# Splitting the value slabs of the second FFN's up projection into float32r halves

## The chip, the cores and the metric

The kernel runs on all 8 cores of one Trainium2 chip. Each core computes 64 of the 512 output frames on its own, from a window of frames that ends with them, and there is no exchange between cores. The metric is the device time in microseconds (us) of the slowest core. A profiled execution also gives the span from the first to the last instruction of each core.

## The reference, cut to what matters

The model has two layers: a Mamba-2 mixer with a ConvFFN, then sliding-window attention with a second ConvFFN. The change lies in the up projection of the second ConvFFN, of which half the columns are gates and half are values:

```python
D_MODEL, D_FF, FFN_CONV = 1024, 2816, 3

def conv_ffn(h, up, conv_w, conv_b, down):
    u = causal_dwconv(h @ up, conv_w, conv_b)
    gate, val = jnp.split(u, 2, axis=-1)
    return (jax.nn.silu(gate) * val) @ down

ffn = conv_ffn(rmsnorm(h, f_norm_pre[i]), f_up[i], f_conv_w[i], f_conv_b[i], f_down[i])
h = h + rmsnorm(ffn, f_norm_post[i])
```

## The kernel before

Every core keeps channels on the 128 partitions and frames along the free axis. In the second FFN it needs 66 frames (64 and two of history, `NQ`). All large weights come as slabs of 128 by 1024 float32 numbers (512 KB), 216 in all. SyncE alone issues their loads, in order, into 22 places of SBUF (`raw` 8, `more` 5, `further` 9, in `PLACES`); the load of a slab waits for the slab that held its place before.

The up projection of the second FFN is slabs `U1` to `U1`+43, in eleven rounds of four: two gate slabs, then two value slabs. A slab is eight weight blocks of 128 by 128, one for each tile `c` of 128 input channels. Round 0 runs apart (line L628), on other inputs. Rounds 1 to 10 are one line, L651: for each slab eight matmuls in float32, each of which TensorE runs as two passes (two weight loads, two MATMUL records). The moving operand `hs1` has 66 frames, filled with zeros to 128 columns. So a round is 64 passes, and the ten rounds are 640.

Behind each round VectorE (DVE) scales the four results out of PSUM into `u1` (L1487), multiplies gate by value of the round before (`f1_product`, L1471) and, once ScalarE (ACT) has made the first tap of the convolution (four instructions, L1019), adds the other two taps (eight, L1498). ACT then applies SiLU (L1023). PSUM banks 0 to 2 take turns, so TensorE waits for the `u1` of three rounds back. The down projection (L657) follows, with eight transposes (L671) of the residual among its matmuls.

In the first layer the kernel has a form that it does not use here: a weight slab is copied by ACT to float32r (the high half, L699 and L925), DVE subtracts that from the slab (the low half, L213 and L1315), and TensorE multiplies in float32r, one pass for each matmul: high weights by high and low data, low weights by high data (L228 to L230, and L477, L478). The order of the work is written out by hand for every engine; each engine runs its list in order and waits on semaphores.

Of the kernel before, what the change touches and what calls it, by code (L numbers as in the profile page):

```python
# [12 lines left out]
P = 128  # L13
# [52 lines left out]
VALUE_BANKS = ((5, 6), (2, 3))  # L66
MIX_BANKS = (0, 1)
APART_BANKS = (0, 3)

MORE0 = OUT0 + RING  # L70
FURTHER0 = KV0 + RING + MORE
# [22 lines left out]
def split_order(n):  # L94

    return n // GROUP_SLABS * 3 + n % GROUP_SLABS if n < N_IN and n % GROUP_SLABS < 3 else None


class Core:
# [24 lines left out]
def mid(ap, n):  # L124

    p, f = ap.shape
    return ap.rearrange("p (o f) -> p o f", o=1).to_broadcast([p, n, f])
# [8 lines left out]
def sp_program(k, sp):  # L136
    def slab(n):
        place, before, _ = PLACES[n]
        if before is not None and split_order(before) is not None:
            sp.wait_ge(*k.lo_ready(before))  # L140
        elif before is not None:
            sp.wait_ge(k.slab_used, before + 1)
        elif n == MORE0:
            sp.wait_ge(k.slab_used, N_IN)
        elif n == FURTHER0:
            sp.wait_ge(k.slab_used, KV0)
        sp.dma_start(k.raw[place], k.d_slabs[n * P:(n + 1) * P, :]).then_inc(k.raw_loaded[place], 16)

    def x_tiles(*tiles):
        for c in tiles:  # L150
            sp.dma_start(k.h[:, c, :], k.d_x[c, :, :]).then_inc(k.x_loaded[c], 16)

    sp.dma_start(k.par[:, 0:KT], k.d_par[:, 0:KT]).then_inc(k.scales_loaded, 16)
    x_tiles(0)
    sp.dma_start(k.wdt[:, :], k.d_wdt).then_inc(k.wdt_loaded, 16)
    slab(0)
    x_tiles(1, 2)
    slab(1)
    x_tiles(3, 4)
    slab(2)  # L160
    x_tiles(5, 6, 7)
    sp.dma_start(k.par[:, KT:N_COLS], k.d_par[:, KT:N_COLS]).then_inc(k.par_loaded, 16)
    sp.dma_start(k.hpar[:, :], k.d_hpar).then_inc(k.small_loaded, 16)
    sp.dma_start(k.dtmask[:, :], k.d_dtmask).then_inc(k.small_loaded, 16)
    for half in range(2):
        rows = slice(64 * half, 64 * half + 64)
        sp.dma_start(k.dskip[rows, :], k.d_dskip[half:half + 1, :].to_broadcast([64, 16])).then_inc(k.small_loaded, 16)
    for n in range(3, U0):
        slab(n)
    sp.dma_start(k.nsink[:, :], k.d_sinks.to_broadcast([NQ, 16])).then_inc(k.late_loaded, 16)  # L170
    sp.dma_start(k.amask[:, :], k.d_amask).then_inc(k.late_loaded, 16)
    sp.dma_start(k.colmask[:, :], k.d_colmask.to_broadcast([P, NQ])).then_inc(k.late_loaded, 16)
    sp.dma_start(k.rows[:, :], k.d_rows.to_broadcast([OUT, DM])).then_inc(k.late_loaded, 16)
    for n in range(U0, N_SLABS):
        slab(n)
    for half in range(2):
        sp.wait_ge(k.final_done, half + 1)
        t = slice(half * 512, (half + 1) * 512)
        sp.dma_start(k.d_out[:, t], k.down[:, half, :]).then_inc(k.stored, 16)
    sp.wait_ge(k.stored, 32)  # L180
# [37 lines left out]
def pe_program(k, pe):  # L218
# [19 lines left out]
    def slab_ready(n):  # L238
        if split_order(n) is not None:
            pe.wait_ge(*k.lo_ready(n))  # L240
        else:
            place, _, held = PLACES[n]
            pe.wait_ge(k.raw_loaded[place], 16 * held)

    def weights(n, c, w=P):
        return k.raw[PLACES[n][0]][:, c * w:(c + 1) * w]
# [394 lines left out]
    sum_squares(k.h1sq_done, 0, 4)  # L641
    sum_squares(k.h1sq_done, 1, 4)
    pe.wait_ge(k.hs1_done, 2)
    for ct in range(1, CT1):
        if ct >= 3:
            pe.wait_ge(k.u1_done, ct - 2)
        for i in range(4):
            n = U1 + 4 * ct + i
            slab_ready(n)
            for c in range(KT):  # L650
                last = pe.matmul(ps[:, ct % 3, i * P:(i + 1) * P], weights(n, c), k.hs1[:, c, :], start=(c == 0), stop=(c == KT - 1))  # L651
            last.then_inc(k.slab_used, 1)

    def down_pair(p, ct):

# [10 lines left out]
        slab_ready(D1 + 2 * p + 1)  # L666

    for p in range((FT - LATE) // 2):
        if p == 2:
            for c in range(KT):  # L670
                last = pe.transpose(ps[0:OUT, 6 + c // 4, (c % 4) * P:(c % 4 + 1) * P], k.h1[:, c, 2:NQ], k.ident[:, :])  # L671
            last.then_inc(k.residual_ready, 1)
        pair_ready(p)
        for ct in range(2):
            down_pair(p, ct)
# [12 lines left out]
def act_program(k, act):  # L688
# [308 lines left out]
    probs_by_keys(3)  # L997
    o_copy(1)


    for half in range(2):
        act.wait_ge(k.mixt_done, half + 1)
        act.activation(k.sqs[:, 4 * half:4 * half + 4, 0:NQ], k.mixt[:, 4 * half:4 * half + 4, :], ACT.Square).then_inc(k.osq_done, 1)
    act.wait_ge(k.sq1_summed, 1)
    rsqrt(k.rpost1[:, :], ps[:, 7, 0:NQ]).then_inc(k.rcol_done, 1)
    for half in range(2):
        act.wait_ge(k.h1_done, half + 1)
        act.activation(k.sqs[:, 4 * half:4 * half + 4, 0:NQ], k.h1[:, 4 * half:4 * half + 4, :], ACT.Square).then_inc(k.h1sq_done, 1)
    act.wait_ge(k.sq1_summed, 2)
    rsqrt(k.rpre1[:, :], ps[:, 4, 0:NQ]).then_inc(k.rcol_done, 1)  # L1010

    for ct in range(CT1):
        q = ct % 2
        act.wait_ge(k.u1_done, ct + 1)
        if ct >= 2:
            act.wait_ge(k.f1_prod_done, ct - 1)
        for i in range(4):
            tile = 2 * ct + i % 2 + (i // 2) * FT
            last = act.activation(k.cv1[q][:, i, :], k.u1[q][:, i, 2:NQ], ACT.Identity,  # L1019
                                  bias=col(k, "f_convb", 2 * FT + tile), scale=col(k, "f_conv", (3 + 2) * 2 * FT + tile))  # L1020
        last.then_inc(k.f1tap0_done, 1)
        act.wait_ge(k.conv1_done, ct + 1)
        act.activation(k.cv1[q][:, 0:2, :], k.cv1[q][:, 0:2, :], ACT.Silu).then_inc(k.f1silu_done, 1)  # L1023
    act.preload_act_table_set(EXP_SET)

    def low_half(half):
# [20 lines left out]
def dve_program(k, dve):  # L1047
# [387 lines left out]
    for half, t in enumerate(halves):  # L1435
        own.done(dve.tensor_tensor(k.mixa[:, t, :], o_half(0, half), by_tile("b_o", 0, half), ALU.add))
    own.wait()
    for half, t in enumerate(halves):
        if half == 0:
            dve.wait_ge(k.half_ready, 1)  # L1440
        else:
            dve.wait_ge(k.slab_used, U1)
        dve.tensor_tensor(k.mixt[:, t, :], o_half(1, half), k.mixa[:, t, :], ALU.add).then_inc(k.mixt_done, 1)
        dve.wait_ge(k.mixt_done, half + 1)
        bf = k.bf[:, 4 * half:4 * half + 4].rearrange("p (i o) -> p i o", o=1).to_broadcast([P, 4, NQ])
        dve.tensor_tensor(k.apart[:, t, NQ:2 * NQ], k.mixt[:, t, :], bf, ALU.mult).then_inc(k.apart_done, 1)
# [9 lines left out]
    for half, t in enumerate(halves):  # L1456
        own.wait()
        dve.tensor_tensor(k.h1[:, t, :], k.mixw[:, t, :], k.h[:, t, Q0T:SEQ], ALU.add).then_inc(k.h1_done, 1)
        if half == 0:
            weigh(halves[1])  # L1460
        dve.wait_ge(k.h1_done, half + 1)
        dve.tensor_tensor(k.hs1[:, t, 0:NQ], k.h1[:, t, :], by_tile("f_pre", KT, half), ALU.mult).then_inc(k.hs1_done, 1)
    dve.wait_ge(k.rcol_done, 2)
    own.link(dve.tensor_tensor(k.rpre1[:, :], k.rpre1[:, :], k.colmask[:, :], ALU.mult))
    own.link(dve.tensor_tensor(k.rboth[:, :], k.rpre1[:, :], k.rpost1[:, :], ALU.mult))
# [10 lines left out]
    for ct in range(CT1):  # L1476
# [7 lines left out]
            own.wait()  # L1484
            dve.tensor_tensor(k.u1[q][:, :, :], k.u1[q][:, :, :], k.mixa[:, 0:4, :], ALU.add).then_inc(k.u1_done, 1)
        else:
            dve.tensor_tensor(k.u1[q][:, :, :], ps[:, ct % 3, :].rearrange("p (i q) -> p i q", i=4)[:, :, 0:NQ],  # L1487
                              mid(k.rpre1[:, :], 4), ALU.mult).then_inc(k.u1_done, 1)
        if ct:
            f1_product(ct - 1)  # L1490
        dve.wait_ge(k.u1_done, ct + 1)
        dve.wait_ge(k.f1tap0_done, ct + 1)
        for s in (1, 2):
            if s == 2:
                own.wait()
            for i in range(4):
# [4 lines left out]
                if s == 1:  # L1501
                    own.done(ins)
        ins.then_inc(k.conv1_done, 1)
    f1_product(CT1 - 1)

    for half in range(2):
# [16 lines left out]
def trunk(nc, d_x, d_slabs, d_wdt, d_par, d_hpar, d_dskip, d_sinks, d_rows, d_dtmask, d_amask, d_colmask, d_out):  # L1523
# [5 lines left out]
    with ExitStack() as ctx:  # L1529
# [17 lines left out]
        with ExitStack() as st:  # L1547
# [46 lines left out]
            with ExitStack() as s1:  # L1594
# [11 lines left out]
                with ExitStack() as s2:  # L1606
# [1 line left out]
                    k.rpost1, k.rpre1 = sb(s2, "rpost1", [P, NQ]), sb(s2, "rpre1", [P, NQ])  # L1608
                    k.f1 = sb(s2, "f1", [P, FT, OUT])
                    k.u1, k.cv1 = two(s2, "u1", [P, 4, NQ]), two(s2, "cv1", [P, 4, OUT])  # L1610
                    k.lowd, k.down = sb(s2, "lowd", [OUT, 2, 512]), sb(s2, "down", [OUT, 2, 512])
                    k.outw, k.junk = sb(s2, "outw", [OUT, 2, 512]), sb(s2, "junk", [OUT, 2, 512])
                    k.ss, k.rcol = sb(s2, "ss", [OUT, 3]), sb(s2, "rcol", [OUT, 1])

        k.ps = ctx.enter_context(nc.psum_tensor("ps", [P, 8, 512], F32))
        def sems(*names):
# [35 lines left out]
            "h1_done", "hs1_done", "h1sq_done", "u1_done", "f1tap0_done", "conv1_done", "f1silu_done", "f1_prod_done")  # L1652
        k.down_ready, k.lowd_done, k.down_done, k.residual_ready, k.ss_done, k.ss_added, k.final_done = sems(
            "down_ready", "lowd_done", "down_done", "residual_ready", "ss_done", "ss_added", "final_done")
        k.raw_loaded = [ctx.enter_context(nc.semaphore(f"raw_loaded{s}")) for s in range(RING + MORE + FURTHER)]
        k.ptb_done = [ctx.enter_context(nc.semaphore(f"ptb_done{i}")) for i in range(2)]
        k.cs_loaded = [ctx.enter_context(nc.semaphore(f"cs_loaded{i}")) for i in range(2)]
# [99 lines left out]
```

## Time and profile before

| | before |
|---|---|
| median of 3 runs | 647.29 us (647.06 to 647.31) |
| the profiled execution | 646.32 us |
| its span, slowest core (core 2) | 644.6 us (other cores from 642.9) |
| PE busy, of the span | 98% |
| PE weight loads busy | 89% |
| DVE busy | 55% |
| ACT busy | 43% |
| chain that ended last, share of line L651 | 11% |

Busy means that an instruction of the engine was in flight. Matmuls overlap, so a PE that is busy all the time is not at its peak: what one matmul costs is read from how far apart the starts are, or from the chain of work, which gives each piece only the time until the next one takes over. "PEclk" is the granted TensorE clock, 1.00 for 2.4 GHz and 0.50 for 1.2 GHz.

### The profile page before, as it was taken

What the parts mean: (1) busy time and instruction counts of PE and PEld (TensorE: products, weight loads), DVE (VectorE), ACT (ScalarE), POOL (GpSimd) and SP (SyncE); (2) the same over time, 40 slices, a digit from 0 to 9 for tenths busy, and PEclk for the clock granted to TensorE, in tenths of its full rate; (3) what the DMA queues carried; (4) which work ended last, traced back from release to release, by engine and by line L of the source; (5) the groups of instructions that cost most, each with busy time, mean ns of one, the idle gap of its engine ahead of it and who ended that gap; (6) DMA issues with size and microseconds to landing.
All of it is one profiled execution on the core that took longest, in us unless ns stands there. A gap on an engine that the chain in (4) does not pass through costs nothing.

```text
span 644.6 us, 10332 instructions; the slowest of 8 cores (642.9 to 644.6 us)
## 1 busy us (share of the span) xinstructions
PE 629.1 (98%) x4047; PEld 575.6 (89%) x4047; DVE 355.7 (55%) x795; ACT 280.0 (43%) x606; POOL 10.0 (2%) x23
## 2 busy tenths in 40 slices
PE   6999999999999999999999999999999999999995
PEld 5798889888898989899999999999999889999951
DVE  3778876869686866400555544575563733423322
ACT  4658656564747364201533332444463431322321
POOL 0000000000000000000200000000002000000000
PEclk9999999999999999999999999999999999999999
DMA  8835526162433333485376666677769919999840
GB/s 238 284 116 149 163 88 190 52 196 65 164 98 132 99 130 117 148 295 186 105 260 202 207 199 199 198 209 230 229 205 323 339 46 305 299 303 290 296 163 16
DMA packets 38090, 121.41 MB, mean 188 GB/s; under 512 B 4536, under 2 KB 9050, under 8 KB 38042
## 3 DMA queue, kind: packets, MB, share of 16 engines
q1 hardware_dynamic: 33674, 116.49, 56.4%
q10 hardware_dynamic: 4368, 4.26, 2.7%
q8 instruction: 32, 0.52, 0.4%
q14 instruction: 16, 0.13, 0.1%
HBM read 120.43 MB, written 0.31 MB: 187 GB/s over the span
## 4 chain that ended last, share of the span: by engine, by line
PE 90%; DVE 4%; ACT 2%; DMA 1%; issue 1%; SPq 0%; DVEq 0%
PE ps L466 18%; PE ps L651 11%; PE ps L236 9%; PE ps L230 6%; PE ps L228 6%; PE ps L229 6%; PE ps L477 5%; PE ps L408 4%; PE ps L657 3%; PE ps L478 2%; PE ps L578 2%; PE ps L506 2%; PE ps L499 2%; DMA raw<-in_slabs 1%; PE ps L332 1%; PE ps L314 1%
## 5 line engine op out<-in xcount | busy, mean ns | idle before, releaser
L228 PE MATMUL ps<-hs,whi 128*128 128x512 f32 x192 | 77.9, 406 | 0.0
L466 PE MATMUL ps<-hs,raw 128*128 128x194 f32 x464 | 77.6, 328 | 0.2
L466 PEld LDWEIGHTS ps<-hs,raw 128*128 128x128 f32 x464 | 76.4, 189 | 0.7 <-ACT hs L910 0.6
L230 PE MATMUL ps<-hs,wlo 128*128 128x512 f32 x192 | 75.1, 391 | 0.0
L229 PE MATMUL ps<-hs,whi 128*128 128x512 f32 x192 | 74.9, 390 | 0.0
L1102 DVE SCALAR_TENSOR_TENSOR cacc<-xbc,par,cacc 128x511 f32<-128x511 f32 (+3 forms) x96 | 63.9, 666 | 6.2 <-ACT cacc L765 3.9
L236 PE MATMUL ps<-hw,raw 128*128 128x194 f32 (+1 forms) x384 | 65.8, 328 | 0.0
L236 PEld LDWEIGHTS ps<-hw,raw 128*128 128x128 f32 x384 | 64.0, 189 | 0.6
L477 PE MATMUL ps<-f,dhi 128*128 128x384 f32 x176 | 50.5, 360 | 0.2 <-DVE dlo L1315 0.2
L938 ACT ACTIVATE cv<-u,par 128x192 f32<-128x192 f32 x44 | 21.7, 540 | 53.0 <-DVE u L1321 53.0
L478 PE MATMUL ps<-f,dlo 128*128 128x192 f32 x176 | 44.1, 250 | 0.0
L228 PEld LDWEIGHTS ps<-hs,whi 128*128 128x128 f32 x192 | 36.1, 188 | 7.9 <-issue 0.2
L230 PEld LDWEIGHTS ps<-hs,wlo 128*128 128x128 f32 x192 | 36.0, 188 | 7.8
L229 PEld LDWEIGHTS ps<-hs,whi 128*128 128x128 f32 x192 | 36.1, 188 | 7.4 <-issue 0.2
L466 PE MATMUL ps<-hs,more 128*128 128x194 f32 x240 | 40.0, 327 | 0.0
L466 PEld LDWEIGHTS ps<-hs,more 128*128 128x128 f32 x240 | 39.6, 189 | 0.0
L1332 DVE SCALAR_TENSOR_TENSOR cv<-u,par,cv 128x192 f32<-128x192 f32 x88 | 31.8, 415 | 9.6 <-ACT cv L938 9.6
L765 ACT ACTIVATE cacc<-xbc,par 128x512 f32<-128x512 f32 (+1 forms) x32 | 23.9, 747 | 28.9 <-DVE xbc L1091 15.4
L213 DVE TENSOR_TENSOR wlo<-raw,whi 128x1024 fp32r<-128x1024 f32 x24 | 29.3, 1220 | 12.2 <-ACT whi L699 12.2
L478 PEld LDWEIGHTS ps<-f,dlo 128*128 128x128 f32 x176 | 33.6, 191 | 0.0
L477 PEld LDWEIGHTS ps<-f,dhi 128*128 128x128 f32 x176 | 33.0, 188 | 0.4 <-issue 0.4
L1321 DVE TENSOR_TENSOR u<-ps,rpre 128x388 f32<-128x388 f32 x22 | 12.4, 562 | 35.6 <-PE ps L466 29.9
(241 smaller groups left out, 1043.8 us busy)
## 6 DMA issues: line engine op xcount, KB each, us to landing
raw<-in_slabs SPq DMA_DIRECT2D x132, 512.0 KB, 5.6
more<-in_slabs SPq DMA_DIRECT2D x50, 512.0 KB, 5.0
further<-in_slabs SPq DMA_DIRECT2D x34, 512.0 KB, 6.4
csb<-cs_scratch ACTq DMA_DIRECT2D x8, 514.0 KB, 5.0
h<-in_x SPq DMA_DIRECT2D x8, 256.0 KB, 9.2
par<-in_par SPq DMA_DIRECT2D x1, 306.0 KB, 10.4
rows<-in_rows SPq DMA_DIRECT2D x1, 256.0 KB
out<-down SPq DMA_DIRECT2D x2, 128.0 KB, 2.3
```

The costliest lines, as they stand in the source:

```text
L213: eng.tensor_tensor(k.wlo[i % HALVES][:, :], k.raw[PLACES[n][0]], k.whi[i % HALVES][:, :], ALU.subtract).then_inc(k.lo_ready(n)[0], 1)
L228: pe.matmul(ps[:, bank, :], wh, k.hs[:, c, 0, :], start=(c == 0), stop=False)
L229: pe.matmul(ps[:, bank, :], wh, k.hs[:, c, 1, :], start=False, stop=False)
L230: return pe.matmul(ps[:, bank, :], wl, k.hs[:, c, 0, :], start=False, stop=(c == KT - 1))
L236: return pe.matmul(ps[:, bank, 0:src.shape[1]], weights(n, c), src, start=(c == 0), stop=(c == KT - 1))
L408: last = pe.matmul(ps[:, m, 0:width], weights(n, m), src, start=False, stop=False)
L466: up = lambda n, c, bank: pe.matmul(ps[:, bank, 0:NU], weights(n, c), k.hs0[:, c, :], start=(c == 0), stop=(c == KT - 1))
L477: pe.matmul(ps[:, m, 0:2 * NV], wh, k.f0[:, kk, :, :].rearrange("p s t -> p (s t)"), start=start, stop=False)
L478: return pe.matmul(ps[:, m, 0:NV], wl, k.f0[:, kk, 0, :], start=False, stop=stop)
L651: last = pe.matmul(ps[:, ct % 3, i * P:(i + 1) * P], weights(n, c), k.hs1[:, c, :], start=(c == 0), stop=(c == KT - 1))
L1102: ins = dve.scalar_tensor_tensor(out=dst, in0=src, scalar=col(k, "a_conv", (3 - s) * 32 + tile), in1=dst, op0=ALU.mult, op1=ALU.add)
L1332: ins = dve.scalar_tensor_tensor(out=k.cv[q][:, v, :], in0=k.u[q][:, v, 2 - s:NU - s], scalar=w, in1=k.cv[q][:, v, :], op0=ALU.mult, op1=A ...
```

## The change

In rounds 1 to 10 the two gate slabs stay as they were. The two value slabs are split: ACT copies each to float32r (`w1hi`), DVE subtracts (`w1lo`), with four pairs of buffers. The frames are split once into `h12`, 66 high columns and 66 low columns side by side. For each weight block TensorE then runs one float32r matmul of the high weights by all 132 columns and one of the low weights by the 66 high columns, in place of the two passes by 128 columns. DVE adds the low columns' product in two more instructions for each round. Each round uses two PSUM banks, from 6, 0 and 2 on. SyncE reloads the place of a split slab once its low half is made, instead of once TensorE has used it. The transposes of the residual come two steps later in the down projection.

```diff
--- before.py
+++ after.py
@@ -66,6 +66,8 @@
+UP_BANKS = (6, 0, 2)
+UP_HALVES = 4
...
+def up1_split(n):
+
+    ct, i = (n - U1) // 4, (n - U1) % 4
+    return 2 * (ct - 1) + i - 2 if U1 <= n < D1 and ct and i >= 2 else None
...
@@ -138,6 +146,8 @@
             sp.wait_ge(*k.lo_ready(before))
+        elif before is not None and up1_split(before) is not None:
+            sp.wait_ge(k.w1lo_done, up1_split(before) + 1)
         elif before is not None:
...
@@ -238,6 +248,8 @@
+        elif up1_split(n) is not None:
+            pe.wait_ge(k.w1lo_done, up1_split(n) + 1)
         else:
...
@@ -641,15 +653,37 @@
+    def up1_native(n, out):
+
+        slab_ready(n)
+        for c in range(KT):
+            last = pe.matmul(out, weights(n, c), k.hs1[:, c, :], start=(c == 0), stop=(c == KT - 1))
+        last.then_inc(k.slab_used, 1)
+
+    def up1_halves(n, bank, at):
+
+        slab_ready(n)
+        s = up1_split(n) % UP_HALVES
+        for c in range(KT):
+            wh, wl = (w[s][:, c * P:(c + 1) * P] for w in (k.w1hi, k.w1lo))
+            end = c == KT - 1
+            if not end:
+                pe.matmul(ps[:, bank, at:at + 2 * NQ], wh, k.h12[:, c, :], start=(c == 0), stop=False)
+            pe.matmul(ps[:, bank, at:at + NQ], wl, k.h12[:, c, 0:NQ], start=False, stop=False)
+            if end:
+                last = pe.matmul(ps[:, bank, at:at + 2 * NQ], wh, k.h12[:, c, :], start=False, stop=True)
+        last.then_inc(k.slab_used, 1)
+
     for ct in range(1, CT1):
-        if ct >= 3:
-            pe.wait_ge(k.u1_done, ct - 2)
-        for i in range(4):
-            n = U1 + 4 * ct + i
-            slab_ready(n)
-            for c in range(KT):
-                last = pe.matmul(ps[:, ct % 3, i * P:(i + 1) * P], weights(n, c), k.hs1[:, c, :], start=(c == 0), stop=(c == KT - 1))
-            last.then_inc(k.slab_used, 1)
+        if ct >= 2:
+            pe.wait_ge(k.u1_done, max(1, ct - 2))
+        bank = UP_BANKS[(ct - 1) % 3]
+        for i in range(2):
+            up1_native(U1 + 4 * ct + i, ps[:, bank, i * 2 * NQ:i * 2 * NQ + P])
+        if ct == 1:
+            pe.wait_ge(k.h12_done, 2)
+        for i in range(2):
+            up1_halves(U1 + 4 * ct + 2 + i, bank + 1, i * 2 * NQ)
...
     for p in range((FT - LATE) // 2):
-        if p == 2:
+        if p == 4:
+            pe.wait_ge(k.u1_done, CT1)
...
@@ -997,7 +1032,17 @@
+    def up1_high(ct, i):
+        n = U1 + 4 * ct + 2 + i
+        s = up1_split(n)
+        if s >= UP_HALVES:
+            act.wait_ge(k.slab_used, n - 4 * UP_HALVES // 2 + 1)
+        place, _, held = PLACES[n]
+        act.wait_ge(k.raw_loaded[place], 16 * held)
+        act.activation(k.w1hi[s % UP_HALVES][:, :], k.raw[place], ACT.Copy).then_inc(k.w1hi_done, 1)
+
+    up1_high(1, 0)
+    up1_high(1, 1)
...
@@ -1006,6 +1051,8 @@
+    act.wait_ge(k.hs1_done, 2)
+    act.activation(k.h12[:, :, 0:NQ], k.hs1[:, :, 0:NQ], ACT.Copy).then_inc(k.h12_done, 1)
     act.wait_ge(k.sq1_summed, 2)
...
@@ -1019,8 +1066,12 @@
         last.then_inc(k.f1tap0_done, 1)
+        if ct + 2 < CT1:
+            up1_high(ct + 2, 0)
         act.wait_ge(k.conv1_done, ct + 1)
         act.activation(k.cv1[q][:, 0:2, :], k.cv1[q][:, 0:2, :], ACT.Silu).then_inc(k.f1silu_done, 1)
+        if ct + 2 < CT1:
+            up1_high(ct + 2, 1)
...
@@ -1435,6 +1486,14 @@
+    def up1_low(ct, i):
+        n = U1 + 4 * ct + 2 + i
+        s = up1_split(n)
+        dve.wait_ge(k.w1hi_done, s + 1)
+        dve.tensor_tensor(k.w1lo[s % UP_HALVES][:, :], k.raw[PLACES[n][0]], k.w1hi[s % UP_HALVES][:, :], ALU.subtract).then_inc(k.w1lo_done, 1)
+
+    up1_low(1, 0)
...
@@ -1460,6 +1519,10 @@
+    dve.wait_ge(k.h12_done, 1)
+    dve.wait_ge(k.hs1_done, 2)
+    dve.tensor_tensor(k.h12[:, :, NQ:2 * NQ], k.hs1[:, :, 0:NQ], k.h12[:, :, 0:NQ], ALU.subtract).then_inc(k.h12_done, 1)
+    up1_low(1, 1)
...
@@ -1484,10 +1547,16 @@
-            dve.tensor_tensor(k.u1[q][:, :, :], ps[:, ct % 3, :].rearrange("p (i q) -> p i q", i=4)[:, :, 0:NQ],
-                              mid(k.rpre1[:, :], 4), ALU.mult).then_inc(k.u1_done, 1)
+            bank = UP_BANKS[(ct - 1) % 3]
+            src = ps[:, bank:bank + 2, 0:4 * NQ].rearrange("p b (i q) -> p b i q", i=2)
+            both = k.rpre1[:, :].rearrange("p (b i q) -> p b i q", b=1, i=1).to_broadcast([P, 2, 2, NQ])
+            own.done(dve.tensor_tensor(k.u1[q][:, :, :].rearrange("p (b i) q -> p b i q", b=2), src[:, :, :, 0:NQ], both, ALU.mult))
+            own.link(dve.tensor_tensor(k.mixa[:, 0:2, :], src[:, 1, :, NQ:2 * NQ], mid(k.rpre1[:, :], 2), ALU.mult))
+            dve.tensor_tensor(k.u1[q][:, 2:4, :], k.u1[q][:, 2:4, :], k.mixa[:, 0:2, :], ALU.add).then_inc(k.u1_done, 1)
         if ct:
             f1_product(ct - 1)
+        if 0 < ct < CT1 - 1:
+            up1_low(ct + 1, 1)
...
@@ -1501,6 +1570,8 @@
         ins.then_inc(k.conv1_done, 1)
+        if ct + 2 < CT1:
+            up1_low(ct + 2, 0)
```

On TensorE, at the start of round 1 (the hardware's order; `hs` is the frames, `raw` and `more` the slabs' places, and a name in brackets a semaphore that the instruction waits for), the list of before reads:

```order
L617 MATMUL ps<-sqs,ones 128x66 x3
L651 MATMUL ps<-hs,raw 128x128 [waits raw_loaded6,hs1_done]
L651 MATMUL ps<-hs,raw 128x128 x7
L651 MATMUL ps<-hs,raw 128x128 [waits raw_loaded7]
L651 MATMUL ps<-hs,raw 128x128 x7
L651 MATMUL ps<-hs,more 128x128 [waits raw_loaded8]
L651 MATMUL ps<-hs,more 128x128 x7
L651 MATMUL ps<-hs,more 128x128 [waits raw_loaded9]
```

and the list of the change, at the same place (`w1hi` and `w1lo` are the halves of the weights, `h` stands for `h12`):

```order
L660 MATMUL ps<-hs,raw 128x128 [waits raw_loaded6,hs1_done]
L660 MATMUL ps<-hs,raw 128x128 x7
L660 MATMUL ps<-hs,raw 128x128 [waits raw_loaded7]
L660 MATMUL ps<-hs,raw 128x128 x7
L671 MATMUL ps<-h,w1hi 128x132 [waits w1lo_done,h12_done]
L672 MATMUL ps<-h,w1lo 128x66
```

The two gate slabs stay, and the third slab's wait is for DVE's low half instead of a load; a row of before without halves is two passes, a row with halves is one.

On DVE, from the end of round 1's work to round 2's, the list of the change reads:

```order
L1494 TENSOR_TENSOR w1lo<-more,w1hi 128x1024 [waits w1hi_done]
L1553 TENSOR_TENSOR u<-ps,rpre 128x264 [waits slab_used]
L1554 TENSOR_TENSOR mixa<-ps,rpre 128x132
L1555 TENSOR_TENSOR u<-u,mixa 128x132 [waits dve_own]
L1534 TENSOR_TENSOR f<-cv 128x128 [waits f1silu_done,conv1_done]
L1494 TENSOR_TENSOR w1lo<-raw,w1hi 128x1024 [waits w1hi_done]
L1567 SCALAR_TENSOR_TENSOR cv<-u,par,cv 128x64 [waits f1tap0_done,u1_done]
L1567 SCALAR_TENSOR_TENSOR cv<-u,par,cv 128x64 x3
```

Of these the two rows of `w1lo`, the `mixa` row and the `u<-u,mixa` row are new; the second `w1lo` stands where DVE waited for ACT's first taps.

On ACT, around the same rounds of the change:

```order
L1066 ACTIVATE cv<-u,par 128x64 [waits u1_done]
L1066 ACTIVATE cv<-u,par 128x64 x3
L1042 ACTIVATE w1hi<-more 128x1024 [waits raw_loaded12]
L1072 ACT_TABLE_LOAD
L1072 ACTIVATE cv<-cv 128x128 [waits conv1_done]
L1042 ACTIVATE w1hi<-raw 128x1024 [waits raw_loaded0]
```

The two `w1hi` rows are new, one ahead of SiLU and one behind it; they make the halves of a round that comes two rounds later. The table load was there before.

## Rows read from the trace of the kernel before

**Rows 1.** Core spans and clocks; then the page's shares of the chain.

```profile
core 2: 644.6 us, clock 0.998
core 5: 644.0 us, clock 0.994
...
PE 90%; DVE 4%; ACT 2%; DMA 1%; issue 1%; SPq 0%; DVEq 0%
```

**Rows 2.** Chain that ended last, from the up projection on: start us, us, what.

```profile
536.68 1.73 PE ps L617 x16
...
545.60 71.52 PE ps L651 x640
617.12 3.58 PE ps L657 x16
```

**Rows 3.** Timeline of weight loads in the first FFN's down projection: start, us, line.

```profile
441.22 0.19 PEld L478 LDWEIGHTS ps<-f,dlo 128*128 128x128 f32 x1
441.40 0.19 PEld L477 LDWEIGHTS ps<-f,dhi 128*128 128x128 f32 x1
441.51 0.19 PEld L478 LDWEIGHTS ps<-f,dlo 128*128 128x128 f32 x1
441.68 0.19 PEld L477 LDWEIGHTS ps<-f,dhi 128*128 128x128 f32 x1
441.79 0.19 PEld L478 LDWEIGHTS ps<-f,dlo 128*128 128x128 f32 x1
```

**Rows 4.** Timeline of matmuls in the Mamba input projection, 512 columns, float32r.

```profile
106.62 0.39 PE L228 MATMUL ps<-hs,whi 128*128 128x512 f32 x1
...
107.53 0.39 PE L229 MATMUL ps<-hs,whi 128*128 128x512 f32 x1
```

**Rows 5.** The page's groups: line, engine, form, count, busy, mean ns.

```profile
L699 ACT ACTIVATE whi<-raw 128x1024 fp32r<-128x1024 f32 x24 | 25.1, 1047 | 9.0 <-DMA raw<-in_slabs 5.8 <-PE ps L230 3.2
L213 DVE TENSOR_TENSOR wlo<-raw,whi 128x1024 fp32r<-128x1024 f32 x24 | 29.3, 1220 | 12.2 <-ACT whi L699 12.2
```

**Rows 6.** DVE's timeline over one round: start, us, what, idle before and releaser.

```profile
567.13 0.43 DVE L1487 TENSOR_TENSOR u<-ps,rpre 128x264 f32<-128x264 f32 x1 [3.36 <-PE ps L651]
567.48 0.28 DVE L1471 TENSOR_TENSOR f<-cv 128x128 f32<-128x128 f32 x1
569.13 1.78 DVE L1498 SCALAR_TENSOR_TENSOR cv<-u,par,cv 128x64 f32<-128x64 f32 x8 [1.37 <-ACT cv L1019]
574.27 0.43 DVE L1487 TENSOR_TENSOR u<-ps,rpre 128x264 f32<-128x264 f32 x1 [3.36 <-PE ps L651]
```

**Rows 7.** ACT's timeline over the same round.

```profile
567.60 1.44 ACT L1019 ACTIVATE cv<-u,par 128x64 f32<-128x64 f32 x4 [3.49 <-DVE u L1487]
570.95 0.31 ACT L1023 ACTIVATE cv<-cv 128x128 f32<-128x128 f32 x1 [1.92 <-DVE cv L1498]
```

**Rows 8.** ACT and DVE ahead of round 1, timeline.

```profile
531.88 0.42 ACT L1003 ACTIVATE sqs<-mixt 128x264 f32<-128x264 f32 x1 [4.80 <-DVE mixt L1443]
531.41 0.43 DVE L1443 TENSOR_TENSOR mixt<-ps,mixa 128x264 f32<-128x264 f32 x1 [2.87 <-PE ps L578]
545.64 0.32 ACT L704 ACTIVATE rpre<-ps,eps 128x66 f32<-128x66 f32 x1 [4.15 <-PE ps L617]
546.28 0.23 DVE L1464 TENSOR_TENSOR rpre<-rpre,colmask 128x66 f32<-128x66 f32 x1 [4.78 <-ACT rpre L705]
```

**Rows 9.** SyncE's timeline of loads, and how long they take to land by the page.

```profile
493.18 10.07 SPq L147 DMA_DIRECT2D more<-in_slabs  x5
...
more<-in_slabs SPq DMA_DIRECT2D x50, 512.0 KB, 5.0
```

**Rows 10.** Core 2, a stretch: busy PE, PEld, DVE, ACT, POOL; clock, DMA, GB/s.

```profile
549.20:610.00 60.80, 60.80 (x547) 60.80 (x546) 20.75 (x88) 16.01 (x44) 0.00 (x0) 1.00 0.91 296
```

**Rows 11.** Core 5, early stretches, the same columns.

```profile
4.91:8.32 3.41, 1.45 (x10) 1.01 (x10) 1.09 (x2) 1.14 (x2) 0.00 (x0) 1.00 0.96 263
8.32:11.74 3.42, 3.42 (x18) 3.42 (x18) 2.09 (x3) 2.28 (x3) 0.00 (x0) 0.50 0.96 291
11.74:15.15 3.41, 3.41 (x18) 2.14 (x17) 2.73 (x4) 2.46 (x3) 0.00 (x0) 1.00 0.99 321
```

**Rows 12.** Chain on core 5 within the middle one of those stretches.

```profile
8.84 2.35 PE ps L279 x11
```

More of the change, by code:

```diff
@@ L1610, in trunk @@
                     k.u1, k.cv1 = two(s2, "u1", [P, 4, NQ]), two(s2, "cv1", [P, 4, OUT])
-                    k.lowd, k.down = sb(s2, "lowd", [OUT, 2, 512]), sb(s2, "down", [OUT, 2, 512])
-                    k.outw, k.junk = sb(s2, "outw", [OUT, 2, 512]), sb(s2, "junk", [OUT, 2, 512])
                     k.ss, k.rcol = sb(s2, "ss", [OUT, 3]), sb(s2, "rcol", [OUT, 1])
+                    k.h12 = sb(s2, "h12", [P, KT, 2 * NQ], F32R)
+                    with ExitStack() as s3:
+                        later = [sb(s3, f"w1{x}{i}", [P, DM], F32R) for i in (2, 3) for x in ("hi", "lo")]
+                        first = [sb(s3, f"w1{x}{i}", [P, DM], F32R) for i in (0, 1) for x in ("hi", "lo")]
+                        k.w1hi, k.w1lo = (first + later)[0::2], (first + later)[1::2]
+                    with ExitStack() as s3:
+                        k.lowd, k.down = sb(s3, "lowd", [OUT, 2, 512]), sb(s3, "down", [OUT, 2, 512])
+                        k.outw, k.junk = sb(s3, "outw", [OUT, 2, 512]), sb(s3, "junk", [OUT, 2, 512])
         k.ps = ctx.enter_context(nc.psum_tensor("ps", [P, 8, 512], F32))
@@ L1654, in trunk @@
             "down_ready", "lowd_done", "down_done", "residual_ready", "ss_done", "ss_added", "final_done")
+        k.w1hi_done, k.w1lo_done, k.h12_done = sems("w1hi_done", "w1lo_done", "h12_done")
         k.raw_loaded = [ctx.enter_context(nc.semaphore(f"raw_loaded{s}")) for s in range(RING + MORE + FURTHER)]
```

## The prediction

> **What bounds the kernel now.** I read the cores and the shares of the chain first [rows 1]: the spans lie close together, and 90% of the longest is TensorE. Then the chain itself from the second up projection on [rows 2]. The ten rounds that the change touches are one piece of TensorE alone, 71.52 us for 640 passes, 111.75 ns a pass and 7.15 us a round, and the down projection starts the moment they end. In the timelines of one round DVE is idle for 3.36 us before it scales the next result and for 1.37 us ahead of the taps [rows 6], and ACT for 3.49 and 1.92 us [rows 7]. TensorE waits for neither. Loads keep up, at 296 GB/s and a DMA share of 0.91 [rows 10]. So what a round costs is what its passes cost, and only a wait that reaches TensorE, or another price for a pass, moves the end.
>
> **What a pass is made of.** A pass is a weight load and a stream of columns, and its slot is set by the longer of the two. The sum of squares streams only 66 columns a pass, and its 16 passes still take 1.73 us, 108 ns each [rows 2]. The native pass with 128 columns takes 111.75. So here columns are not what costs: nearly all of the slot is the weight load. This matters because the change halves the columns and keeps the number of weight loads: two passes for each block before, two float32r matmuls for each block after.
>
> **The price of the new pair.** Float32r stands in two places of this trace. With 512 columns four matmuls take 0.91 us [rows 4], 227.5 ns each or 0.444 ns a column. In the first FFN's down projection a high matmul of 384 columns and a low one of 192 alternate; the weight loads start 0.11 and 0.17 to 0.18 us apart, in turn, and a pair takes 0.285 us [rows 3]. By columns the pair would be 576 times 0.444, 256 ns. The high one alone would be 171 by that rate and leaves 114 for the low one, whose columns need only 85. The short matmul's slot is therefore its weight load again, about 0.11. The new matmuls have 132 and 66 columns, 59 and 29 ns of streaming: both should be load-bound. Bounds of a slot: 108 (rows 2's short pass) and 111.75 (the native pass), so 216 to 223.5 ns a pair, against 223.5 now. I take 217, since the float32r loads of rows 3 are nearer to the 66-column pass. Above that: in rows 4 a matmul takes 14 ns more than 512 columns at 2.4 GHz (213). If such an extra sat on top of a load-bound slot, a pair would cost about 245.
>
> The Trainium skill ("TensorE: Matmul & The Clock Gate", Weight-path perf modes) says that weights load through a fast path when there are 128 of them and their type is not float32. By that rule float32r halves would load faster than native slabs, and the pair could fall towards its 88 ns of columns: the sum would be tens of us better than mine. Rows 3 speak against it, as the low matmul would then take 85 and the pair 256.
>
> **The change part by part.**
> - TensorE: 20 value slabs, 160 pairs, each 6.5 ns cheaper: -1.0 us (0 at 223.5, -1.2 at 216, +3.4 at 245). A round becomes 32 native passes, 3.58 us, and 16 pairs, 3.47 us: 7.05 us.
> - ACT: two copies of a slab a round. The same copy takes 1.05 us [rows 5]. With its 1.44 and 0.31 [rows 7] ACT has 3.9 us of work in a 7.05 us round. No table load is added.
> - DVE: two subtractions a round of 1.22 us [rows 5], and the scaling of u becomes three instructions, 0.43 (four tiles as now), and two over half as many elements that I price at the product's 0.28 each [rows 6]. A round is 0.43 + 0.28 + 0.28 + 0.28 + 1.78 + 2.44 = 5.5 us, some 5.8 with the gaps between, of 7.05. This is the cover to watch: 1.2 us is left.
> - Deadlines. Let a round end at T. u is ready at T+1.1, the product at T+1.4, the next round's second low half at T+2.7. TensorE wants it after 3.58 us of gate passes and one value slab, T+5.3. The taps start at T+2.7, as ACT's 1.44 us after u are over by then, and end at T+4.5; the first low half of the round after next ends at T+5.8 and is wanted at T+10.6. Every half is early by 2.6 us or more. u is late by 0.7 us against now, but three pairs of banks give it two more rounds.
> - The start. ACT's first two copies stand ahead of the squares, for which it sits idle 4.80 us, and the first subtraction ahead of mixt, DVE idle 2.87 [rows 8]; 2.1 and 1.2 us fit. Their slabs are the first two of five loads issued from 493.2 us, some 5 us to landing [rows 9], so they lie there by 528. The split of the frames (528 elements, between 0.42 and 1.05 on ACT, 0.43 and 1.22 on DVE) and the second subtraction fall into 4.15 us of ACT's idle time and 4.78 of DVE's ahead of the first rsqrt [rows 8]: at most 2.4 us on DVE. Were that cover gone, the first round's u would be late, not TensorE.
> - SyncE: a split slab's place comes free when its low half is made, which is before TensorE ends the slab, so no load is later. Need rises from 293 to 297 GB/s.
> - The end: the down projection's first pairs need products made long before, the eight transposes wait for the last u, ready 1.1 us after the rounds, while they stand four steps of 1.8 us behind [rows 2]. Nothing.
>
> **The clock.** Full speed is not granted whatever TensorE does. On core 5, after a stretch in which TensorE was busy only 1.45 of 3.41 us at 1.00, the next 3.42 us were granted 0.50 [rows 11], and there a pass took 2.35/11 = 214 ns [rows 12]. At the next stretch the clock is 1.00 again. The change makes sparse stretches of another kind: for 3.5 us of each round the array streams 59 + 29 = 88 ns of each 217, where the native passes stream nearly always, while the weight loads run back to back. No stretch of the trace is like it for so long; the 66-column passes last 1.7 us at a time and are denser. Whether weight loads alone keep the clock cannot be read from this trace. The stretches come ten times. One fall for 3.4 us over native passes does 16 of them where 30.6 would have run: 14.6 passes of 111.75, 1.6 us. Against: no idle time is added. For: sparse streaming is what this stretch has in common with core 5's, and of eight cores the slowest counts.
>
> The Trainium skill (the same page, Loop structure matters) holds that back-to-back matmuls with no wait between them stay warm. By that rule no fall comes, and the sum is -1.0.
>
> **Cases and times.** The sum is made against the profiled execution, 646.3 us, 1.0 below the median; on the median's scale:
> - Forecast, 0.34: load-bound pairs, and the slowest core loses one stretch of clock. -1.0 + 1.6 = +0.6: 647.9 (646.9 to 648.6).
> - No fall, 0.31: -1.2 to 0: 646.1 to 647.3.
> - The clock falls twice or more, or once with pairs at 223.5 (rival on the other side, slower), 0.17: two falls and -1.0 give +2.3, two and 223.5 give +3.3: 648.9 to 650.6. It decides as soon as one core of eight has two falls.
> - The extra of rows 4 on top of each slot, or DVE late, 0.11: +3.4, 650.7. DVE becomes the bound only if a subtraction takes over 1.8 us instead of 1.22.
> - The change does what its halves promise, weights load faster, 0.04: between 20 us (88 ns a pair: 160 times 135) and a few.
> - Others, 0.03.
>
> What a measurement can tell here is about 0.2%, 1.3 us. Faster by more: the fast loads, and the best of no fall, 0.11. Slower by more: two falls, the extra, and the top of the forecast, 0.32. Within: 0.57. The forecast's own range is 646.9 to 648.6; 646.0 to 650.7 leaves out the fast loads and a little beyond either end.
>
> **What would show it.** The profile after should have w1hi at 1.05 and w1lo at 1.22 us, loads of the halves 0.11 apart, value slabs of 1.74 us and gate slabs of 1.79, no idle time of TensorE ended by w1lo, and a granted clock under 1.00 for a stretch between 549 and 617 us on some cores. A clock of 1.00 throughout with a round of 7.05 is the second case. I am wrong if a pair is far from 217, or TensorE waits for DVE.

## The result and the profile after

The change makes the kernel slower: 649.29 us in the median of 14 executions against 647.02 for the kernel before. The ratio, of means, is 1.0045 (95% interval 1.0024 to 1.0066), 2.9 us. Executions in which a die was held at a lower clock for other reasons are left out of the ratio. Of the eleven that remain, two took 653.22 and 654.38 us, each for the sake of a single core; the other nine lie between 647.99 and 649.30, and their mean is 2.0 us above that of before. Neither of the two was traced, so what held up their one core stays open. The profiled execution took 648.5 us against 646.3 before, its slowest core is now core 6, and the order of the cores is the first thing to look at (core, span, mean granted clock):

```profile
core 0: 645.0 us, clock 0.997
core 1: 646.6 us, clock 0.992
core 2: 644.3 us, clock 0.998
core 3: 643.1 us, clock 0.996
core 4: 645.3 us, clock 0.995
core 5: 646.5 us, clock 0.993
core 6: 646.8 us, clock 0.993
core 7: 645.2 us, clock 0.995
```

Cores 2 and 3 are where they were, cores 1, 5 and 6 are some 3 us longer, at a lower clock, and cores 4 and 7 lie between. (Core 0 is 0.9 us longer at no lower clock: it reaches the rounds 1.0 us later than before.) The answer lies in what tells core 2 from core 6. First core 2, the ten rounds in one stretch (columns as in [rows 10]):

```profile
545.16:616.72 71.56, 71.56 (x643) 71.49 (x642) 49.91 (x141) 36.41 (x71) 0.00 (x0) 1.00 0.90 294
```

The clock is 1.00 and the rounds take 71.56 us. Before they took 71.52 by the chain [rows 2], and 71.61 counted as here, from the first start of the rounds to the first of the down projection. Not a tenth of a microsecond is won. Why, is in the timeline of the weight loads of a value slab on that core, to be read beside [rows 3]:

```profile
556.71 0.19 PEld L671 LDWEIGHTS ps<-h,w1hi 128*128 128x128 f32 x1
556.82 0.19 PEld L672 LDWEIGHTS ps<-h,w1lo 128*128 128x128 f32 x1
556.93 0.19 PEld L671 LDWEIGHTS ps<-h,w1hi 128*128 128x128 f32 x1
557.05 0.19 PEld L672 LDWEIGHTS ps<-h,w1lo 128*128 128x128 f32 x1
557.16 0.19 PEld L671 LDWEIGHTS ps<-h,w1hi 128*128 128x128 f32 x1
```

Four loads in 0.45 us, 112 ns each, as regular as native passes and at their price of 111.75. The matmuls of the same slab are not regular:

```profile
556.66 0.24 PE L672 MATMUL ps<-h,w1lo 128*128 128x66 f32 x1
556.74 0.31 PE L671 MATMUL ps<-h,w1hi 128*128 128x132 f32 x1
556.88 0.24 PE L672 MATMUL ps<-h,w1lo 128*128 128x66 f32 x1
```

They start 0.08 and 0.14 us apart in turn. So TensorE can start one matmul 0.08 us behind another, and what comes evenly, every 112 ns, is the weight load. Now core 6, the stretch ahead of the first fall, the fall, the full clock behind it, the second fall and the rest:

```profile
555.36:558.77 3.41, 3.41 (x33) 3.41 (x33) 1.85 (x5) 1.26 (x2) 0.00 (x0) 1.00 0.81 250
558.77:562.18 3.41, 3.41 (x18) 3.41 (x18) 3.01 (x9) 2.28 (x5) 0.00 (x0) 0.50 0.92 314
...
562.18:603.14 40.96, 40.96 (x369) 40.96 (x368) 27.90 (x76) 19.57 (x38) 0.00 (x0) 1.00 0.89 281
603.14:606.56 3.42, 3.42 (x18) 3.42 (x18) 2.80 (x8) 2.07 (x5) 0.00 (x0) 0.50 1.00 295
606.56:619.22 12.66, 12.66 (x114) 12.59 (x113) 6.37 (x20) 3.31 (x8) 0.00 (x0) 1.00 0.82 253
```

TensorE is busy for all of each stretch, and yet the clock is granted at 0.50 (1.2 GHz) for 3.4 us twice, each time right behind a pair of value slabs: in all eight such falls on the eight cores, the last matmul of a pair starts 0.07 to 0.29 us before the clock falls. In each stretch of 0.50, 18 matmul records fall where the stretch ahead has 33. The chain inside the first one shows their price:

```profile
558.87 3.26 PE ps L660 x15
```

That is 217 ns a pass. The ten rounds take 74.82 us on core 6 (544.40 to 619.22), 3.26 more than on core 2: 1.63 for each fall. By the granted clocks of the eight cores, cores 1, 5 and 6 fell twice within the rounds, 4 and 7 once, 0, 2 and 3 not at all, and the length of the rounds follows: 71.56, 73.19 or 74.82 us and nothing between. That is eight falls on eight cores, 1.63 us a core, and the mean of the eight spans rose by 1.65. Every core has ten pairs of value slabs and at most two of them lose the clock; which ones, and why three cores lose none, stays open.

The side work is hidden. DVE's round on core 6 (start, us, what, idle before) against [rows 6]:

```profile
574.82 0.43 DVE L1553 TENSOR_TENSOR u<-ps,rpre 128x264 f32<-128x264 f32 x1 [1.69 <-PE ps L674]
575.17 0.28 DVE L1554 TENSOR_TENSOR mixa<-ps,rpre 128x132 f32<-128x132 f32 x1
575.49 0.30 DVE L1555 TENSOR_TENSOR u<-u,mixa 128x132 f32<-128x132 f32 x1
575.71 0.29 DVE L1534 TENSOR_TENSOR f<-cv 128x128 f32<-128x128 f32 x1
575.91 1.22 DVE L1494 TENSOR_TENSOR w1lo<-further,w1hi 128x1024 fp32r<-128x1024 f32 x1
577.36 1.78 DVE L1567 SCALAR_TENSOR_TENSOR cv<-u,par,cv 128x64 f32<-128x64 f32 x8 [0.23 <-ACT cv L1066]
579.06 1.22 DVE L1494 TENSOR_TENSOR w1lo<-raw,w1hi 128x1024 fp32r<-128x1024 f32 x1
```

DVE still waits 1.69 us for TensorE in each round, where it was 3.36. No wait of TensorE for a low half appears in the list of waits.

### The profile page after: what moved, and what is told of

It reads as the page before. It is cut to its first block, busy times and chain, and to the rows that moved or that the text cites. A ratio compares the mean times of both kernels' runs of the same rounds, so it can differ in the third digit from the quotient of the medians.

```text
span 646.8 us, 10413 instructions; the slowest of 8 cores (643.1 to 646.8 us)
## 1 busy us (share of the span) xinstructions
PE 631.7 (98%) x4047; PEld 578.6 (89%) x4047; DVE 384.3 (59%) x836; ACT 299.6 (46%) x627; POOL 9.9 (2%) x23
## 4 chain that ended last, share of the span: by engine, by line
PE 90%; DVE 4%; ACT 2%; DMA 1%; issue 1%; SPq 0%; DVEq 0%
PE ps L478 18%; PE ps L246 9%; PE ps L240 6%; PE ps L238 6%; PE ps L239 6%; PE ps L660 6%; PE ps L489 5%; PE ps L420 4%; PE ps L671 3%; PE ps L691 3%; PE ps L490 2%; PE ps L590 2%; PE ps L518 2%; PE ps L672 2%; PE ps L511 2%; DMA raw<-in_slabs 1%
## 5 line engine op out<-in xcount | busy, mean ns | idle before, releaser
L672 PE MATMUL ps<-h,w1lo 128*128 128x66 f32 x160 | 33.9, 248 | 0.0
```

The lines of the kernel that those rows point to most:

```text
L672: pe.matmul(ps[:, bank, at:at + NQ], wl, k.h12[:, c, 0:NQ], start=False, stop=False)
```

## The experiments

The theory after the result: the float32r pairs cost what the native passes cost, because both are paced by two weight loads, and the whole loss is the fall of the clock behind sparse streaming. The main rival: the loss comes from the side work, the new order of banks or the loads, and the clock is an accompaniment.

The kernels ran on three chips, where in nearly every execution, of the kernel before too, several cores were held at 0.81 of full clock from about 489 to 649 us. The comparison below is therefore that of the cores that were not held (mean clock over 0.985, span under 650 us), pooled over all executions of a kernel, each as the mean of its spans; the interval is 95%, drawn by resampling executions.

| kernel | core spans | mean us | interval |
|---|---|---|---|
| before, beside the experiments | 214 | 644.00 | 643.90 to 644.12 |
| the change, in the first result | 108 | 645.10 | 644.77 to 645.35 |
| the change, beside the experiments | 40 | 645.35 | 645.04 to 645.64 |
| low weights stream 132 columns | 116 | 643.90 | 643.78 to 644.02 |
| gate and value slabs in turn | 28 | 644.14 | 643.86 to 644.33 |
| side work, native matmuls | 45 | 644.10 | 643.83 to 644.32 |
| before, native passes over 66 columns | 24 | 644.14 | 643.81 to 644.33 |
| sparser: 66 columns in both | 21 | 647.00 | 646.46 to 647.71 |
| sparser, slabs in turn | 26 | 643.86 | 643.70 to 644.13 |
| high weights alone | 10 | 626.03 | 625.71 to 626.45 |

A mean over cores is milder than the metric, since only the slowest core of eight counts there. The mean of the change in the first result also leaves out the two lone cores, at 651.5 and 652.6 us, that lift its ratio. So its 1.1 us stand beside the 2.0 us of the other nine executions, and not beside 2.9.

### Denser: the low weights stream all 132 columns

```diff
-            pe.matmul(ps[:, bank, at:at + NQ], wl, k.h12[:, c, 0:NQ], start=False, stop=False)
+            pe.matmul(ps[:, bank, at:at + 2 * NQ], wl, k.h12[:, c, :], start=False, stop=False)
```

> The low-weight matmul streams all 132 columns of h12 instead of the 66 high ones; nothing is left out (the product of both low halves is added). It has the same two weight loads for each block. Clock theory (the loss is the fall of the granted clock after sparse streaming, and a slot of 112 ns is the weight load): slots stay at 112 ns, the ten rounds take 71.6 us on every core, no stretch of clock 0.50 between 549 and 617 us, ratio to before 1.000 (within 0.002), slowest core near 644.6. Rival (the loss comes from the side work on DVE, ACT and the loads, or from the bank order): nothing of that changes, so the ratio stays at 1.0045 and falls remain. Second rival (slots are streaming after all): the value slabs grow by 160 times some 27 ns, 4 us slower than the change.

> The same kernel as the one in which the low-weight matmul streams all 132 columns, once more. Clock theory: no stretch of 0.50 in the rounds on any core, 71.6 us on each, ratio to before 1.000 (within 0.002), below the change by 0.3 to 0.5%. Side-work rival: same as the change.

> The version in which both matmuls of a pair stream 132 columns, nothing left out. Clock theory: ratio to before 1.000 (within 0.002), no stretch of 0.50 in the rounds. Side-work rival: as the change beside it.

Core 0 of the first of these, the ten rounds:

```profile
545.88:617.44 71.56, 71.56 (x642) 71.49 (x641) 49.91 (x141) 36.37 (x71) 0.00 (x0) 1.00 0.92 295
```

In all three profiles no core has a stretch of 0.50 within the rounds, not even those held at 0.81. Every core that was not held takes 71.56 or 71.57 us for them, the pooled spans are those of before, and in the third the ratio to before is 1.0002 (0.9985 to 1.0018). One edit that only adds columns, and leaves copies, subtractions, banks and loads as the change has them, takes the whole loss away. That refutes the main rival. The rival of streaming slots falls too: twice the columns in the low matmul cost nothing.

### The change itself, again

> The change as it is, once more, beside the variants and on their chip. Clock theory: value slabs of 1.79 us (pair slots of 112 ns) and, on most cores, one or two stretches of 3.4 us at clock 0.50 inside the ten rounds, 1.6 us each; cores without one take 71.6 us for the ten rounds, as before. Ratio to before 1.003 to 1.006. Rival (a slow chip made the first result): no falls here, ratio 1.000.

> The change as it is, beside the dense version. Clock theory: ratio to before 1.003 to 1.006 where the cores run at full clock otherwise; undisturbed cores 1.2 us longer than before on average, up to 3.3 us. Rival (it was the chip of the first result): ratio 1.000.

Core 0 of the first of these (the fall, then what is ahead of it and what is behind it):

```profile
586.80:590.21 3.41, 3.41 (x18) 3.41 (x18) 2.81 (x8) 2.08 (x5) 0.00 (x0) 0.50 0.92 334
543.97:586.80 42.83, 42.83 (x386) 42.83 (x386) 30.42 (x86) 23.70 (x45) 0.00 (x0) 1.00 0.93 298
590.21:617.16 26.95, 26.95 (x242) 26.88 (x241) 16.66 (x48) 10.59 (x22) 0.00 (x0) 1.00 0.84 266
```

Its rounds take 73.19 us, one fall, and core 1's 71.56, none. In the second, two of the four cores at full clock fall once within the rounds, and two fall once right behind the last pair of value slabs, where the down projection pays. The loss is not one chip's. In the second the ratio was 1.0146 (1.0118 to 1.0174), set by cores held at 0.81; the dense version beside it has 1.0002 there. That ratio is no measure of the change at full clock, but it has the same cause: on the ten held cores of the two profiles the clock falls to 0.50 again and again and the rounds take 94.1 to 95.6 us, where the held cores of the dense version, of the one with slabs in turn, of the side work and of the 66 native columns take 85.4 to 85.5, without a fall.

### Slabs in turn: the sparse stretch in two halves

```diff
         for i in range(2):
-            up1_native(U1 + 4 * ct + i, ps[:, bank, i * 2 * NQ:i * 2 * NQ + P])
...
+            up1_native(U1 + 4 * ct + 2 * i, ps[:, bank, i * 2 * NQ:i * 2 * NQ + P])
...
+            up1_halves(U1 + 4 * ct + 2 * i + 1, bank + 1, i * 2 * NQ)
```

> Gate and value slabs take turns (gate, value, gate, value) instead of gate, gate, value, value; the same matmuls, copies and subtractions, nothing left out. A sparse stretch is then 1.8 us long instead of 3.6, and comes twice as often. Clock theory: no falls, 71.6 us on every core, ratio to before 1.000 (within 0.002). If it is the share of sparse work over the whole stage that counts and not how long it lasts in one piece, the falls stay and the ratio is 1.003 to 1.006. Side-work rival: unchanged at 1.0045.

The value slabs' places in the order of loads, and the numbers of the slabs that ACT and DVE split, follow.

```profile
544.02:615.58 71.56, 71.56 (x642) 71.49 (x641) 49.91 (x141) 36.37 (x71) 0.00 (x0) 1.00 0.95 293
```

That is core 0's row for the ten rounds: no fall, as on every other core. The same matmuls in another order cost what before cost. So the mean over the stage is not what decides: here a sparse stretch of 1.8 us between dense ones did no harm, and in the change one of 3.6 us sometimes did.

### Side work with native matmuls

```diff
-            up1_halves(U1 + 4 * ct + 2 + i, bank + 1, i * 2 * NQ)
+            up1_native(U1 + 4 * ct + 2 + i, ps[:, bank + 1, i * 2 * NQ:i * 2 * NQ + P])
```

> All side work of the change (ACT's copies, DVE's subtractions and its three instructions on u, the two-bank order, the later transposes), but TensorE multiplies the value slabs natively, as before, and SyncE waits for their use as before; nothing is left out, the low product's instructions handle copies of the same values. Clock theory: 71.5 us for the ten rounds on every core, no falls, ratio 1.000 (within 0.002). Side-work rival: 1.003 to 1.005, with TensorE waiting for DVE or with slots over 112 ns.

The chain on core 0, from the rounds on (start, us, what):

```profile
544.46 71.52 PE ps L658 x640
615.98 4.43 PE ps L689 x19
```

Exactly the 71.52 us of before [rows 2], with all of ACT's and DVE's new work in place. Its price is nothing. TensorE does not wait for the halves in this kernel, and SyncE waits for TensorE as before; that those waits cost nothing is seen in the dense version, which has them.

### Native passes over 66 columns

```diff
-                last = pe.matmul(ps[:, ct % 3, i * P:(i + 1) * P], weights(n, c), k.hs1[:, c, :], start=(c == 0), stop=(c == KT - 1))
+                last = pe.matmul(ps[:, ct % 3, i * P:i * P + NQ], weights(n, c), k.hs1[:, c, 0:NQ], start=(c == 0), stop=(c == KT - 1))
```

> The kernel before, with the native passes of rounds 1 to 10 over the 66 real columns instead of the 128 padded ones; nothing left out. If a pass is its weight load: slots stay 112 ns, 71.5 us. If it is columns, up to 160 times four times 50 ns, tens of us faster. On the clock: its streaming, 66 columns at two beats, fills about half of a slot, where the pairs of the change fill about four tenths. I expect no falls and a ratio of 1.000; falls like those of the change, 1.003 to 1.006, would say that this much streaming is too sparse as well.

```profile
543.99 71.47 PE ps L651 x640
```

The chain on core 0: 71.47 us, 111.7 ns a pass with half the columns. A pass here is its weight load; the zeros up to 128 columns cost nothing, and at 66 columns the native passes do not need them for the clock either: no core shows a fall within the rounds. A column of a native pass takes twice as long as one in float32r: in the trace of before, passes of 194 columns (L466) start 164 ns apart, 0.85 ns a column, against 0.444 [rows 4]. So 66 native columns stream for some 56 ns of each slot of 112, an estimate by that rate, where the change's pair streams for 88 of two such slots.

### Sparser, and sparser in turn

```diff
-                pe.matmul(ps[:, bank, at:at + 2 * NQ], wh, k.h12[:, c, :], start=(c == 0), stop=False)
+                pe.matmul(ps[:, bank, at:at + NQ], wh, k.h12[:, c, 0:NQ], start=(c == 0), stop=False)
```

> Both matmuls of a pair stream only the 66 high columns, so the product of high weights and low frames is left out; same weight loads, same work on DVE and ACT. Clock theory: the sparse stretch is sparser, 132 columns for a pair instead of 198, so the clock falls in more of the rounds: at least three falls on a core, 1.6 us each, ratio to before 1.006 to 1.02. Slots stay at 112 ns at full clock. Rival (what matters is that a float32r pair runs at all, not how much it streams): as the change, 1.0045. If slots were streaming: 160 times 27 ns faster, 4 us.

> The two earlier edits together: gate and value slabs take turns, and both matmuls of a pair stream only the 66 high columns (the product of high weights and low frames is left out). If the clock falls by how long the sparse stretch is in one piece: no falls, the ten rounds at 71.6 us on every core, spans as before (about 644). If it falls by how sparse the matmuls themselves are: falls as in the sparser kernel, spans some 3 us longer than before.

Both kernels leave out the product of the high weights and the low frames. The last matmul of a slab has the same edit, and DVE's instructions for the low columns read the high ones. The sparser kernel's two falls on core 0, and the sparser kernel with slabs in turn on its core 1, the ten rounds:

```profile
573.67:577.09 3.42, 3.42 (x18) 3.42 (x18) 3.12 (x11) 2.38 (x5) 0.00 (x0) 0.50 0.93 268
611.22:614.63 3.41, 3.41 (x19) 3.41 (x18) 3.10 (x11) 1.44 (x4) 0.00 (x0) 0.50 0.91 306
```

```profile
544.46:615.99 71.53, 71.53 (x643) 71.49 (x642) 49.90 (x141) 36.50 (x71) 0.00 (x0) 1.00 0.96 306
```

The sparser kernel is 3.0 us above before in the mean, the change 1.1 to 1.35: fewer columns, more loss, with the same weight loads and side work. I had expected three falls on a core or more. Of the two cores at full clock, core 0 shows two within its rounds (74.79 us), and core 1 one within them (73.16 us) and one 0.3 us behind their end, so that number was too high. With equal columns the matmuls of a pair start evenly, 112 ns apart, so the uneven starts of the change are not what loses the clock. Taken in turns even these matmuls keep the clock, on the six cores at full clock and on the two held at 0.81. In these kernels both were there at every fall within the rounds: sparse streaming, and a piece of 3.6 us of it.

### High weights alone

```diff
-            wh, wl = (w[s][:, c * P:(c + 1) * P] for w in (k.w1hi, k.w1lo))
...
+            wh = k.w1hi[s][:, c * P:(c + 1) * P]
+            last = pe.matmul(ps[:, bank, at:at + 2 * NQ], wh, k.h12[:, c, :], start=(c == 0), stop=(c == KT - 1))
```

> Only the high weights are multiplied (132 columns), the low half is neither made nor used, so half of the value slabs' weight loads go; the product of the low weights is left out. If a slot is its weight load, a value slab falls from 1.79 to 0.9 us, 160 slots of 112 ns go, 17.9 us; the loads of the slabs then have to come faster than 297 GB/s (a round of 5.4 us wants 390), so part of that comes back as waits for loads in the down projection or the last rounds: 10 to 18 us faster in all, ratio 0.972 to 0.985. If the pair's slots were something that the change could hide (streaming, issue), the gain is under 5 us.

The chain on core 0 over a value pair, and the rounds' and the down projection's stretches:

```profile
550.97 2.46 PE ps L660 x22
553.43 1.74 PE ps L669 x16
```

```profile
544.30:598.00 53.70, 53.70 (x484) 53.63 (x483) 29.34 (x123) 36.14 (x71) 0.00 (x0) 1.00 0.99 321
598.00:616.50 18.50, 18.50 (x91) 6.65 (x92) 3.17 (x13) 3.03 (x6) 0.00 (x0) 1.00 0.84 271
```

Sixteen matmuls now take 1.74 us where sixteen pairs took 3.6. The rounds end after 53.70 us, 17.86 less: 160 loads of 111.6 ns. The whole of it arrives in the spans (18.0 us in the mean); I had expected part of it to be lost to slabs that come late, but the loads rose to 321 GB/s and TensorE waited for none. It shows what sets this stage: the count of weight loads, which the change left as it was. Every load here goes with a matmul of its own, and no run takes one away without the other; that it is the load and not the matmul rests on the even loads and uneven matmuls of the change. The kernel leaves the low weights out and is no replacement.

No version that keeps the whole product of the change beats the kernel before. The dense one and the one with slabs in turn reach it.

## Why the prediction was right or wrong

- **Stage and bound**: right. TensorE alone paces the ten rounds and no other engine or load entered.
- **Slots are weight loads, not columns**: right, and seen three ways: 66 native columns cost as much as 128, 132 low columns as much as 66, and half the loads half the slab.
- **The price of a pair, taken as 217 ns**: wrong, and this is the term that was mis-sized. It is 223.7 (71.56 us less 320 native passes at 111.75 ns, over 160 pairs), at the upper bound of the load-bound case. The 108 ns came from the 16 passes of the sum of squares [rows 2], one short piece of the chain, in which the first two matmuls start 57 ns apart and all others 112, and from the short distance in [rows 3]. That one is 108 ns indeed, but it stands in turn with one of 177, and where loads come evenly they are 112 apart. The 640 native passes at 111.75 were the better row. So the -1.0 us of the sum was 0, and the value slabs of 1.74 us that were to show it took 1.79.
- **Side work, deadlines, the start, SyncE, the end**: right. u was ready 1.0 us after the round's end (1.1 expected), the second low half 2.3 (2.7), the first of the round after 5.5 (5.8).
- **The clock falls for 3.4 us at a time behind the sparse pairs, 1.6 us each**: right in place, mechanism and size, 1.63 measured.
- **How often**: the forecast gave the slowest core one fall. It has two. What came is the slower rival, two falls with pairs at 223.5, which was given 0.17 together with its neighbours: +3.3 expected, +2.9 measured (1.6 to 4.3). The likeliest case, +0.6 us, lies outside the interval, and so does the forecast's own range, which ended at +1.3. The chain of the argument holds, but its count of falls and its pair price were both on the hopeful side.
- **+3.3 against +2.9** is in part luck. Two falls do cost a core 3.3 us, but the rival put them on the core that was slowest before, core 2, and that one has none. Core 6 rose by 3.1 us from 643.7, and the slowest of the eight only from 644.6 to 646.8, 2.2 us. Over nine of the eleven executions it is 2.0; the rest of the 2.9 comes from the two with a lone slow core, which no part of the prediction is about.
- **No fall, because matmuls follow each other without a wait**: refuted. The Trainium skill ("TensorE: Matmul & The Clock Gate", Loop structure matters more than you think) holds that such matmuls stay warm. Here the weight loads ran without a gap, TensorE was busy 3.41 of 3.41 us, and the clock fell; the measurement decides.
- **Faster loads in float32r**: refuted. The trace has them 112 ns apart, as native ones. The Trainium skill (the same page, Weight-path perf modes) has a fast path for 128 weights of a type other than float32; if float32r counts as such a type, the trace does not agree.

## What to carry to other kernels

Before splitting a float32 matmul of few columns into float32r halves, read what its slot is made of: where a slot did not get shorter with fewer columns, it was a weight load here, and only fewer loads helped. An edit that streams less in the same slot is not free, since the granted clock can fall though TensorE never waits; look at the granted clock of each core, not at the busy share. Where a slot has room, fill it with columns that are useful anyway, or put sparse and dense work in turns; both cost nothing here and kept the clock.

## What the runs showed of the hardware that was not expected

- A stretch in which TensorE's weight loads follow each other every 112 ns and PE busy reads 100% can lose the clock: the loads do not keep it. 66 native columns a pass do (71.47 us, clock 1.00), and so do 132 float32r columns for each load.
- On cores held at 0.81 the clock dropped to 0.50 more often than on free ones: six times in the change's rounds on one of them (core 2 of its first repeat), which took 94.2 us, against 85.4 for the dense version's on the same core.
- The loads of the slabs went from 296 to 321 GB/s when TensorE freed places faster, at a DMA share of 0.99, and still kept up.
